# Sixth expert's up weights into memory K/V and retention tables, second expert's down weights earlier, norm parameters behind the last weights

### What does this kernel compute?

```python
mixed = jnp.concatenate([tok, mem_out], axis=-1) @ w_o[l]
x = layer_norm(DEEPNORM_ALPHA * x + mixed, ln1_g[l], ln1_b[l])
ffn = hierarchical_moe(x, w_group[l], b_group[l], w_route[l], b_route[l], w_up[l], w_down[l])
x = layer_norm(DEEPNORM_ALPHA * x + ffn, ln2_g[l], ln2_b[l])
...
def hierarchical_moe(x, w_group, b_group, w_route, b_route, w_up, w_down):
    ...   # top-1 group of 4, then top-2 of its 8 experts
    for g in range(N_GROUPS):
        up = jnp.einsum('td,edf->tef', t, w_up[g])          # 1024 x 512 weights of an expert, float32
        gate, val = jnp.split(up, 2, axis=-1)
        hid = jax.nn.silu(gate) * val * comb[:, g, :, None]
        out = out + jnp.einsum('tef,efd->td', hid, w_down[g])   # 256 x 1024 weights of an expert
```

### What was edited?

Expert 5's up weights get a place of their own, half in `mem_kv_t` (the memory keys and values) and half in `const_t` over the retention tables; `block_s` moves in the table of constants so that 2048 numbers in a row can be overwritten, and `keep_clock`, which runs filler matmuls, reads the first 512 columns of the constants in place of the decay table. Those weights and expert 1's down weights are issued ahead of the wait on `wo_mm`, behind semaphores of the memory attention (`mp_o`, `ms_l`) that come while the memory attention runs. Expert 4's down weights go to `ln_t` in both layers. Expert 9's up weights are issued together with expert 8's, after pair 0's up matmuls. Expert 5's down weights get a semaphore of their own, waited for ahead of pair 2's down matmuls. The norm parameters are issued after the last weights of the stage.

```diff
-                  ("kdecay_s", 2 * RH), ("causal", P), ("causal_s", NS), ("tri_s", NS), ("batch_s", 60),
-                  ("token", 2 * NT), ("target", 2 * NT), ("valid", NT), ("steps", 4), ("mem_head", 2 * MH), ("block_s", DB * NS),
+                  ("kdecay_s", 2 * RH), ("block_s", DB * NS), ("causal", P), ("causal_s", NS), ("tri_s", NS), ("batch_s", 60),
+                  ("token", 2 * NT), ("target", 2 * NT), ("valid", NT), ("steps", 4), ("mem_head", 2 * MH),
...
-        WU_NEXT, WD_NEXT = view(x_cols_t, 0, KD, 512), [view(ln_t, 0, 2, D), view(mem_kv_t, 0, 2, D)]
+        WU_NEXT, WD_NEXT = view(x_cols_t, 0, KD, 512), view(ln_t, 0, 2, D)
+
+        WU_HALVES = [view(mem_kv_t, 0, KD // 2, 512), view(const_t, CONST["decay"][0], KD // 2, 512)]
...
+            def early_experts(l):
+
+                sp.wait_ge(S("small_out"), (32, 96)[l])
+                sp.wait_ge(S("mp_o"), ST * (l + 1))
+                for half in range(2):
+                    sp.dma_start(WU_HALVES[half], up_of(l, 5, slice(4 * half, 4 * half + 4))).then_inc(S("third_in"), 16)
+                sp.wait_ge(S("ms_l"), DB // 2 * (l + 1))
+                down_weights(l, 1, 1)
...
             def next_experts(l):
                 s = PAIRS * l
-                if l:
-                    sp.wait_ge(S("small_out"), 96)
-                third_pair(l, WU_NEXT, WD_NEXT[l], 0)
-                if l:
-                    ln_params(3)
+                sp.dma_start(WU_NEXT, up_of(l, 4, slice(0, KD))).then_inc(S("third_in"), 16)
+                down_of(l, 4, WD_NEXT, "third_in")
                 sp.wait_ge(S("up_done"), s + 1)
-                third_pair(l, WU[1], WD[1], 1)
+                up_weights(l, 4, 0)
+                sp.wait_ge(S("down_done"), s + 1)
+                down_of(l, 5, WD[1], "third_down")
                 down_weights(l, 8, 0)
                 sp.wait_ge(S("up_done"), s + 2)
                 up_weights(l, 3, 1)
                 sp.wait_ge(S("down_done"), s + 2)
                 for b in (2, 3):
                     down_weights(l, 4 + b, b)
-                sp.wait_ge(S("up_done"), s + 3)
-                up_weights(l, 4, 0, (1,))
                 sp.wait_ge(S("down_done"), s + 3)
                 down_weights(l, 9, 1)
-                if l == 0:
-                    ln_params(1)
                 sp.wait_ge(S("up_done"), s + 4)
                 up_weights(l, 5, 1)
                 sp.wait_ge(S("down_done"), s + 4)
...
             def experts(l):
 
+                early_experts(l)
                 sp.wait_ge(S("wo_mm"), 10 * (l + 1))
                 up_weights(l, 0, 0)
-                for b in range(2):
-                    down_weights(l, b, b)
+                down_weights(l, 0, 0)
...
                         for b in (2 * q, 2 * q + 1):
                             down_weights(l, r * 4 + b, b)
+                ln_params(2 * l + 1)
...
             def keep_clock(b, n):
-                lo = CONST["decay"][0]
                 for _ in range(n):
-                    mm(bank(b), ident, const_t[:, lo:lo + 512], start=True, stop=True)
+                    mm(bank(b), ident, const_t[:, 0:512], start=True, stop=True)
...
                 if third:
-                    up[0], down[0] = WU_NEXT, WD_NEXT[l]
+                    up = [[WU_NEXT[:, k, :] for k in range(KD)], [WU_HALVES[k // 4][:, k % 4, :] for k in range(KD)]]
+                    down[0] = WD_NEXT
```

More of the change, by code:

```diff
@@ L336, in build @@
         WD = [view(big, 8192, 2, D), view(big, 8192 + 2048, 2, D), view(mix_t, 0, 2, D), view(mix_t, 2048, 2, D)]
-        WU_NEXT, WD_NEXT = view(x_cols_t, 0, KD, 512), [view(ln_t, 0, 2, D), view(mem_kv_t, 0, 2, D)]
+        WU_NEXT, WD_NEXT = view(x_cols_t, 0, KD, 512), view(ln_t, 0, 2, D)
+        WU_HALVES = [view(mem_kv_t, 0, KD // 2, 512), view(const_t, CONST["decay"][0], KD // 2, 512)]
+        assert CONST["decay"][0] + 2048 <= CONST["block_s"][1]
         xg, yb = view(work, 4832, D), view(work, D, D)
@@ L510, in down_weights, with up_of, down_of @@
                              .rearrange("p a k f -> p (a k) f")).then_inc(S(f"down_in{b // 2}"), 16)
[L512 to L518, removed]
+            def up_of(l, e, k):
+                return w_up[l].rearrange("g e (p k) f -> p (g e) k f", p=P)[:, e, k]
+            def early_experts(l):
[5 more added lines that the diff above has]
+                down_weights(l, 1, 1)
+            def down_of(l, e, to, landed):
+                sp.dma_start(to, w_down[l].rearrange("g e (p k) f -> p (g e) k f", p=P)[:, e]).then_inc(S(landed), 16)
             def next_experts(l):
                 s = PAIRS * l
-                if l:
-                    sp.wait_ge(S("small_out"), 96)
-                third_pair(l, WU_NEXT, WD_NEXT[l], 0)
-                if l:
-                    ln_params(3)
+                sp.dma_start(WU_NEXT, up_of(l, 4, slice(0, KD))).then_inc(S("third_in"), 16)
+                down_of(l, 4, WD_NEXT, "third_in")
                 sp.wait_ge(S("up_done"), s + 1)
-                third_pair(l, WU[1], WD[1], 1)
+                up_weights(l, 4, 0)
+                sp.wait_ge(S("down_done"), s + 1)
+                down_of(l, 5, WD[1], "third_down")
                 down_weights(l, 8, 0)
@@ L1103, in pair @@
                 fewer += 32 * l * (1 - q)
-                up, down = [WU[2 * q], WU[2 * q + 1]], [WD[2 * q], WD[2 * q + 1]]
+                up = [[w[:, k, :] for k in range(KD)] for w in (WU[2 * q], WU[2 * q + 1])]
+                down = [WD[2 * q], WD[2 * q + 1]]
                 if third:
-                    up[0], down[0] = WU_NEXT, WD_NEXT[l]
+                    up = [[WU_NEXT[:, k, :] for k in range(KD)], [WU_HALVES[k // 4][:, k % 4, :] for k in range(KD)]]
+                    down[0] = WD_NEXT
                 pe.wait_ge(S("xgt"), r * 2 + (s + q + 1))
@@ L1116, in pair @@
                         t = slice(SLOTS * j, SLOTS * j + SLOTS)
-                        last = mm(bank(0, rows=(t.start, t.stop)), xgT[:, k, t], up[j][:, k, :],
+                        last = mm(bank(0, rows=(t.start, t.stop)), xgT[:, k, t], up[j][k],
                                   start=(k == 0), stop=(k == KD - 1))
@@ L1129, in pair @@
                     keep_clock(2, 3)
-                if not third:
+                if third:
+                    pe.wait_ge(S("third_down"), 16 * (l + 1))
+                else:
                     pe.wait_ge(S(f"down_in{q}"), r * 32 + (16 * s + 32 - fewer))
```

### What did one profiled run look like?

How to read it: one execution, slowest core, us unless ns; L and a number is a source line. 1 busy time by engine, 2 the same in 40 slices (tenths; PEclk the granted TensorE clock), 3 DMA queues, 4 the chain that set the end, 5 groups by cost and what they waited for, 6 DMA issues and landing times.

```text
span 1375.9 us, 17720 instructions
## 1 busy us (share of the span) xinstructions
PE 1206.5 (88%) x7087; PEld 787.5 (57%) x7087; DVE 472.5 (34%) x1000; ACT 381.2 (28%) x785; POOL 114.0 (8%) x138
## 2 busy tenths in 40 slices
PE   7999999899999777778999998798999999787783
PEld 6999887667644223224879984473686543233231
DVE  2652117657620000002921108626667300000015
ACT  4022324741022111112232316733421121111114
POOL 0000003000011111100200110000000011111100
PEclk9999998799899999999999978998999899999996
DMA  8132232711799999986321406165204999999943
GB/s 329 48 107 92 69 100 74 255 56 46 307 415 424 425 425 426 425 376 232 118 92 47 175 14 199 50 215 186 65 31 178 426 421 424 425 426 426 426 178 120
DMA packets 100882, 318.99 MB, mean 232 GB/s; under 512 B 23214, under 2 KB 56126, under 8 KB 76490
## 3 DMA queue, kind: packets, MB, share of 16 engines
q1 hardware_dynamic: 87866, 287.63, 53.5%
q0 software_dynamic: 12944, 30.36, 5.7%
HBM read 302.23 MB, written 31.44 MB: 243 GB/s over the span
## 4 chain that ended last, share of the span: by engine, by line
PE 56%; DMA 24%; DVE 12%; ACT 4%; issue 2%; SPq 1%; DVEq 0%; POOLq 0%; ACTq 0%
DMA weight_ring<-in_w_up_dram 21%; PE ps L837 9%; PE ps L839 8%; PE ps L838 8%; PE ps L1117 7%; PE ps L1137 3%; PE ps L816 2%; DVE work L2643 2%; DMA work<-stream_rows,ints 1%; DVE small L2649 1%; SPq L504 1%; PE ps L858 1%; PE ps L1200 1%; PE ps L1571 1%; PE ps L1598 1%
## 5 line engine op out<-in xcount | busy, mean ns | idle before, releaser
L2438 DVE TENSOR_TENSOR work<-ps,work 128x256 f32<-128x256 f32 x32 | 13.6, 425 | 422.4 <-ACT work L1879 422.4
L1117 PE MATMUL ps<-expert_weights,work 128*64 128x512 f32 x480 | 120.5, 620 | 29.5 <-DMA expert_weights<-in_w_up_dram 29.5
L1117 PE MATMUL ps<-weight_ring,work 128*64 128x512 f32 x512 | 119.0, 610 | 30.0 <-DMA weight_ring<-in_w_up_dram 30.0
L839 PE MATMUL ps<-mix_cols_r,weight_ring_r 128*128 128x272 f32 x352 | 103.4, 294 | 0.0
L1117 PEld LDWEIGHTS ps<-weight_ring,work 128*64 128x64 f32 x512 | 40.2, 139 | 106.5 <-issue 77.6
L1117 PEld LDWEIGHTS ps<-expert_weights,work 128*64 128x64 f32 x480 | 37.7, 141 | 101.2 <-issue 57.3
L838 PE MATMUL ps<-weight_ring_r,mix_cols_r 128*128 128x384 f32 x256 | 86.9, 339 | 0.0
L1879 ACT ACTIVATE work<-ps 128x256 f32<-128x256 f32 x32 | 12.3, 383 | 254.9 <-PE ps L1117 254.9
L1889 ACT ACTIVATE work<-ps,small 128x512 f32<-128x512 f32 x64 | 40.5, 683 | 124.4 <-PE ps L1137 120.5
L839 PEld LDWEIGHTS ps<-mix_cols_r,weight_ring_r 128*128 128x128 f32 x352 | 67.9, 193 | 0.0
L1137 PE MATMUL ps<-expert_weights,work 128*64 128x512 f32 x240 | 58.7, 599 | 9.4 <-DVE work L2440 6.1
(11 more groups left out here) (479 smaller groups left out, 2299.8 us busy)
## 6 DMA issues: line engine op xcount, KB each, us to landing
weight_ring<-in_w_up_dram SPq DMA_DIRECT2D x64, 1024.0 KB, 17.8
expert_weights<-in_w_up_dram SPq DMA_DIRECT2D x56, 1024.0 KB, 18.2
mix_cols<-in_w_down_dram SPq DMA_DIRECT2D x32, 1024.0 KB, 21.2
expert_weights<-in_w_down_dram SPq DMA_DIRECT2D x30, 1024.0 KB, 19.9
weight_ring<-in_w_in_a_dram SPq DMA_DIRECT2D x8, 1536.0 KB, 6.4
weight_ring<-in_w_kv_shared_dram SPq DMA_DIRECT2D x4, 1536.0 KB, 8.7
expert_weights<-expert_rows SPq DMA_DIRECT2D x6, 1024.0 KB, 9.0
weight_ring<-in_w_o_dram SPq DMA_DIRECT2D x3, 1536.0 KB, 7.2
```

Of the source, the lines that this page charges most:

```text
L839: return mm(o, a_lo, b_r, start=False, stop=(k == KD - 1))
L1117: last = mm(bank(0, rows=(t.start, t.stop)), xgT[:, k, t], up[j][:, k, :], start=(k == 0), stop=(k == KD - 1))
```

### How fast was the old version?

| | before |
|---|---|
| median of 3 runs | 1373.71 us |
| span of the profiled execution | 1375.9 us |
| TensorE (PE) busy | 1206.5 us (88%) |
| VectorE / ScalarE / GpSimd busy | 472.5 / 381.2 / 114.0 us |
| moved by the DMA queues | 318.99 MB, mean 232 GB/s |
| the chain that ended last | PE 56%, DMA 24%, DVE 12%, ACT 4% |
| of it, transfers of up weights into the ring | 21% of the span |

### Did it help?

Run time went down by 1.4%.

The changed kernel took 1350.13 us (median of 4 runs, 1346.41 to 1356.34), the kernel before in the same comparison 1373.09 us (median of 4 runs, 1368.64 to 1375.36). The ratio is 0.9863, with a 95% interval of 0.9819 to 0.9907.

The account below looks back on a forecast made before the run. Transfers were taken to bound the expert stages: 10.8 us saved a layer, less idle losses of 5 and 7 us, leaves about 6 and 4, 10 us in all. Predicted 1363.5 us, between 1354 and 1369.5.

Parts of the forecast that it names:

- bound by transfers: Expert stages: weights and norm parameters pass at 387 GB/s; taking 4.19 MB out of the stream saves 10.8 us a layer.
- the engines would run dry: Expert stages: DMA engines go idle before two refills, losing about 5 us in layer 0 and 7 in layer 1.
- the first gap: Before pair 0's up matmuls end: 14.7 MB of issuable loads run out just then, losing about 1 us.
- 1 + 4 us in layer 0 and 1 + 6 us in layer 1: Expert stages: about 1 us lost at pair 0's refill, some 4 and 6 us more at pair 3's.
- loads of 38 us: Start of each stage: the 14.7 MB that can be issued before pair 0's up matmuls end take 38 us.
- the 1 us for the restart: Refill after pair 0's up matmuls: getting the transfers going again loses about 1 us.
- the second gap: Before pair 3's up matmuls end, set by TensorE: some 4 us lost in layer 0, some 6 in layer 1.
- the 13.6 MB ahead of it: Between pair 0's and pair 3's up matmuls: all that can be issued, taking 35 us, to about 428.5 us in layer 0.
- A gain of 10 us: Both expert stages together: about 6 us in layer 0 and 4 in layer 1 remain after the idle losses.
- The other side: Early transfers delay output projection and routing by 8 us a layer, idle gaps eat the gain: about 1379 us; slower 0.03.
- the room for the early loads: Ahead of the expert stages: 3.15 MB of weights a layer move to where the DMA engines are 14% busy.

### Why was the prediction right in its mechanism and too small in its gain?

**What bounds the kernel.** The prediction said that the expert stages are bound by transfers and that only bytes taken out of their stream count. The runs bear that out in the main. I call "stage" the time from the first issue of a layer's up weights behind the output projection to the first issue behind its last pair of experts. The two expert stages became 7.2 and 6.1 us shorter (277.8 to 270.7 us and 280.6 to 274.5 us), and in a second profiled execution of the changed kernel they were 270.7 and 274.8 us. That is the main cause of the shorter time: 3.15 MB of weights a layer now load while memory attention runs, and 1.05 MB of norm parameters behind the last weights. With both early loads put back into the stream, and the new places, the new order of issues and the late parameters kept, the stages were 275.3 and 278.4 us. So what was kept is worth 2.5 and 2.2 us, near the 2.7 us that the parameters' bytes take, and the early loads 4.6 and 3.9 us of the 8.1 that theirs take. With only the second expert's down weights back in the stream the stages were 270.9 and 278.0 us: in layer 0 nearly all of the gain of the early loads comes from the sixth expert's up weights, in layer 1 nearly all of it from those down weights (one trace of each kernel).

**That the engines would run dry.** The prediction forecast an idle gap of the DMA engines ahead of the refill that waits for the first pair's up matmuls, and a second one ahead of the refill that waits for the fourth pair's, and both are there. With 1.57 MB left out of layer 1's loads ahead of the first gap the stage was 274.7 us, unchanged, and the engines fell to 9 GB/s in the gap; with the same bytes left out behind the fourth pair's up matmuls it was 272.1 us, so there a byte was worth about two thirds of its transfer time. The other way round a gap is not free to fill: the second expert's down weights, 1.05 MB or 2.7 us of transfers, put back ahead of the first gap cost 0.2 us in layer 0 but 3.3 us in layer 1. In layer 1 they filled the first gap, but the second one grew from 1.2 to 3.1 us, as the fourth pair's refill came later, for the reason that follows.

**The step that failed: the sizes of the two gaps, above all of the second.** The prediction put the losses at 1 + 4 us in layer 0 and 1 + 6 us in layer 1. Measured by the busy share of the engines were 2.9 + 0.6 us and 2.1 + 1.2 us (by the bytes moved, 3.4 + 1.3 and 2.8 + 1.9 us). The first gap was put too small by the prediction's own figures: loads of 38 us run out 1.2 us ahead of a first refill that comes 39.2 us into the stage, and that wait was left out beside the 1 us for the restart. In the changed kernel the refill came 39.8 and 39.1 us into the stages; in layer 0 the engines fell off from about 385.5 us, the refill was issued at 387.26 and they were busy again at about 388.2, so the restart alone did take about 1 us. For the second gap the prediction took the end of the fourth pair's up matmuls from the trace of before, as set by TensorE and untouched: 431.30 - 392.21 = 39.1 us behind the end of the first pair's in layer 0 and 1132.96 - 1091.92 = 41.0 us in layer 1. In the changed kernel these are 37.7 and 38.2 us. TensorE was not the whole bound there. The tokens of the second pair of experts are gathered by an indirect DMA over the same DMA engines, and with the engines full TensorE waited for them. The timeline of TensorE before (idle time before an instruction and its releaser in brackets), in layer 0 and in layer 1:

```profile
393.61 1.16 PE L1098 MATMUL ps<-const,work 128*128 128x128 f32 x8 [1.44 <-DMA work<-stream_rows,ints]
...
1094.02 1.96 PE L1098 MATMUL ps<-const,work 128*128 128x128 f32 x8 [2.14 <-DMA work<-stream_rows,ints]
```

and in the changed kernel, where layer 0 has no wait at all:

```profile
387.30 1.16 PE L1103 MATMUL ps<-const,work 128*128 128x128 f32 x8
...
1071.20 1.16 PE L1103 MATMUL ps<-const,work 128*128 128x128 f32 x8 [0.59 <-DMA work<-stream_rows,ints]
```

The wait for the gather fell from 1.44 us to none in layer 0 and from 2.14 to 0.59 us in layer 1, where the first group of matmuls behind it took 1.16 us in place of 1.96: over the 5 us from the end of the wait the granted clock was 0.66 of full speed before. The first gap, which costs transfer time, gives some of it back by letting the gather through. In the kernel that left bytes out ahead of the gap, with the engines nearly empty, there was no wait for the gather at all and the refill came 37.7 us behind the first pair's; with the down weights back in the stream the wait was 1.85 us and the refill came after 40.8 us. Earlier ends of 1.4 and 2.8 us explain a good part of the second gap's missing 3.4 and 4.8 us. For what is left the likeliest reason is that the 13.6 MB ahead of it took longer than the 35 us that the prediction gave them: in layer 0 of the changed kernel the engines ran from about 388.2 to 424.9 us, near 37 us. They share the engines with gathers and scatters; no run isolates that.

**The sum.** A gain of 10 us was predicted where the stages gave 13.2. The first comparison measured 23 us, and its 1350.13 us lies below the range of 1354 to 1369.5 us (its ratio of 0.9863, put on the 1373.71 us from which the prediction started, gives 1354.9 us, just inside). The second comparison of the same two programs measured 14.7 us (1370.81 to 1356.13 us), near what the stages gave. So the forecast time of 1363.5 us was too high by both, and part of the first comparison's 23 us is scatter. The prediction gave the rest of the kernel no scatter at all. In one trace of the changed kernel the rest was 800.8 us and in another 816.1, and in two traces with the old loads 817.5 and 804.9; single runs of the kernel before took 1362.45 to 1378.98 us. On the average of the runs the time outside the stages is still some 3 us shorter than before (1370.81 - 277.8 - 280.6 = 812.4 us over 25 runs; 1362.56 - 275.3 - 278.4 = 808.9 us and 1357.72 - 270.9 - 278.0 = 808.8 us over 10 runs each with the early loads back in whole or part). Whether that is chance or an effect of the change outside its stages is open.

**The other side.** The feared slowdown, early transfers that hold up the output projection and the routing, did not occur: from the first issue of memory values to the first issue of up weights the kernel took 353.02 - 271.86 = 81.2 us before and 347.48 - 267.60 = 79.9 us after in layer 0, and 1052.72 - 967.11 = 85.6 and 1031.58 - 946.09 = 85.5 us in layer 1. The prediction read the room for the early loads at 340 to 350 us, where the engines were 14% busy; in layer 0 the loads were issued at 274 to 278 us and ran until about 285, and before the change the engines were at most 3% busy from 285 to 315 us, so the room was there all the same. That the filler matmuls read other numbers changed nothing that shows: with that alone in the kernel before the ratio was 0.9999 (0.9963 to 1.0035).

### What carries over to other kernels?

In a stage bound by transfers a load moved ahead of it is worth its transfer time only until the free buffers fill up: add up what can be issued before each refill's semaphore and compare it with when that semaphore comes. Bytes left out ahead of such a gap brought nothing (274.7 us with 1.57 MB less), bytes left out behind it did (272.1 us). Before filling such a gap, look for a small gather that lands in it: filled with 1.05 MB of weights it cost 3.3 us in one layer, more than the 2.7 us of their bytes, and 0.2 us in the other. When part of a program scatters by 15 us from one execution to the next, compare the touched part between two markers, which agreed here to 0.3 us, and give the predicted time a range that holds the scatter.

### What did the runs show of the hardware?

- Full DMA engines slow a small gather, and it can cost clock as well. In layer 1 the gather of the tokens for the second pair of experts, issued at 1083.94 us before, released TensorE at 1094.02, 10.1 us later; with the down weights back in the stream 9.8 us (1072.98 to 1082.77), in the changed kernel 8.5 us (1062.66 to 1071.20). With the engines at 9 GB/s it was there less than 7.9 us after its issue (1072.97 to 1080.85, no wait). The Trainium skill, "DMA: Bandwidth & Descriptors", section "Issuing engines are not separate DMA queues", states that transfers from different issuing engines run on the same 16 DMA engines and interleave. The trace agrees: GpSimd's gather took 10.1 us beside SyncE's full stream and less than 7.9 us without it.
- After a wait of about 2 us for that gather the granted clock fell to the lower level for a part of the next 5 us in three traces (waits of 2.14, 2.05 and 1.85 us, a mean clock of 0.66 over the 5 us from the wait's end in each: before, before with other filler numbers, changed with the down weights back), and not in a fourth with a wait of 1.77 us. The length of the wait alone does not tell whether it falls. In layer 0 of the kernel before, 16 matmuls of the same shape took 5.35 us behind a wait for weights of 2.46 us and 3.65 us behind one of 2.58 us:

```profile
553.50 5.35 PE L1117 MATMUL ps<-weight_ring,work 128*64 128x512 f32 x16 [2.46 <-DMA weight_ring<-in_w_up_dram]
...
586.73 3.65 PE L1117 MATMUL ps<-weight_ring,work 128*64 128x512 f32 x16 [2.58 <-DMA weight_ring<-in_w_up_dram]
```

Where it falls differs from one execution of a program to the next: at the end of retention (240 to 260 us) it was 1.00 in one trace of the changed kernel and 0.65 in the other. The two levels are 1.2 and 2.4 GHz, and a mean between 0.5 and 1 is a mix of both. The Trainium skill, "TensorE: Matmul & The Clock Gate", section "HAM oscillation — how this bites in real kernels", describes waits for transfers that send the engine back to the lower clock; the first three waits here agree with it, while the fourth and the one of 2.58 us show that not every such wait does it.
